# Expert weights in neighbouring rows: the layout of a mixture-of-experts load and its matching transposes

## The chip, the cores and the metric

The kernel runs on one core of one Trainium2 chip. The metric is device time in microseconds of one launch: for the kernel before, the median of three runs is 1463.88 us (1462.59 to 1464.76). A core has TensorE (PE, with its weight loads listed apart as PEld), VectorE (DVE), ScalarE (ACT), GpSimd (POOL) and SyncE (SP), which here only issues transfers; the transfers run on 16 DMA engines. All data is float32, partly in the rounded form `fp32r`, in which TensorE takes one pass.

## The reference, cut to what matters

One inference step of a two-layer decoder on 264 tokens (256 of a prompt, 8 of a decoding batch). Each layer ends in a mixture of 16 experts, of which every token uses two:

```
def moe(h, router_w, router_bias, w_gate, w_up, w_down):   # h: 264 x 1024
    ...                                     # router: two experts of one group per token, gate 264 x 16
    a = silu(einsum('td,edf->tef', t, w_gate)) * einsum('td,edf->tef', t, w_up)   # w_gate, w_up: 16 x 1024 x 512
    a = a * gate[..., None]
    return einsum('tef,efd->td', a, w_down)                                       # w_down: 16 x 512 x 1024
```

The sum over `d` (1024) and over `f` (512) may be taken in any order, as long as both factors use the same one. The other parts (gated MLP with chunked mixing, differential attention over a paged cache, layer norms, conditioning) are not touched.

## The kernel before

TensorE contracts over the 128 partitions, so 1024 input rows are 8 blocks of 128 and 512 inner rows are 4. Before, a block is 128 neighbouring rows of the weight: row `k*128 + p` lies on partition `p` in block `k`.

Weights come through a ring of six slots of 16 KB per partition (`wring`, L170). In `moe_loads` (L956) SP issues three transfers of 2 MB per expert: gate, up and down, into slots 0 to 2 for even experts and 3 to 5 for odd ones (L971 to L975, and L991 in the loop). A transfer waits only until its slot was read: gate and up until TensorE used their parts (`part_used`), down until its result is in (`pj_done`). So the ring runs up to two experts ahead of TensorE.

The MoE of layer `l` (`moe`, L558, on TensorE) goes in these stages:

- Router, sort. The tokens lie as rows in three tiles, each split into a rounded high part and a rest (`thi`, `tlo`, L247). The sort (L606 to L610) gathers them by expert: for two halves and eight column blocks `c`, six matmuls each take 128 columns of a token tile as weights and a 0/1 matrix `pickR` as moving operand (264 columns). That is 96 weight loads of 128 columns per layer. ScalarE empties each group into `xg` (L1225), after it has split the first expert's weights (`high`, L1222).
- Experts (`step`, L651). For each expert TensorE runs 48 matmuls of 512 columns for gate and up (`part`, L627), with the tokens as weights and the rounded halves of the expert's weights as moving operands; then the 64 small matmuls of the down projection of the expert before (`down`, L646), whose weights come from `wring`; then it turns the product `atok` (tokens by 512) into `aT` with four transposes of 128 columns each (L663, recorded as L422). ScalarE rounds the weights (`high`, L1215), VectorE takes the rest (`low`, L1673) and forms the product (L1709).
- After the experts a matrix product puts the results back in token order (L689).

In the attention stage VectorE reduces the scores of a sequence over the pages (L1883, L1909): the score tile has the 16 head halves innermost, so neighbours of a sum lie 64 bytes apart; the reductions at L1819 and L1544 read neighbouring elements.

The order of the work is written out by hand on every engine; there is no scheduler. The paths `more_sp` and `more_pe` (L930, L694) serve experts with more than 128 tokens and do not run with these inputs. In the profile all matmuls of the helper `group` stand at L391, of `small` at L422 (transposes) and L425, and all transfers of the helper `load` at L890.

Of the kernel before, what the change touches and what calls it, by code (L numbers as in the profile page):

```python
# [33 lines left out]
P = 128  # L34
D = 1024
C = D // P
TP = 256
NB = 8
T = TP + NB
# [4 lines left out]
FB = FE // P  # L44
# [96 lines left out]
@contextmanager  # L141
def turns(eng, count, per):

    before = {t: t.n for t in per}
    with eng.Fori(0, count) as i:
        for t, k in per.items():
            t.turn = i * k
        yield i
    for t, k in per.items():
        assert t.n - before[t] == k, (t.sem, t.n - before[t], k)  # L150
        t.turn = None
        t.n = before[t] + k * count


def build(nc, a, o):
    with ExitStack() as ctx:
# [6 lines left out]
        def rounded(name, of, first, n):  # L163

            return nc.alloc_sbuf_tensor_at(name, [P, n], F32R, offset=place[of] + 4 * first)[:, :]
# [69 lines left out]
        atok = flatB[:, 512:1024]  # L235
# [13 lines left out]
        pickR = rounded("pickR", "tokB", 0, 3 * SLOT_N).rearrange("p (j n) -> p j n", n=SLOT_N)  # L249
# [58 lines left out]
        def before(l, n):  # L308

            if (l, n) in ((1, 7), (1, 8)):  # L310
                return l, n - 1
            return (l, n - 2) if n >= 2 else (l - 1, n + 10)
# [49 lines left out]
        def _(pe):  # L362
# [10 lines left out]
            def operand():  # L373

                pe.wait_ge(op_ready, op.add())
# [5 lines left out]
            def group(rows, n, pairs, before=lambda j: None):  # L381

                k = banks[0]
                banks[0] += 1
                if k >= NBANK:

                    pe.wait_ge(pj_evac, g.value(NBANK - 1))
                out = pj[k % NBANK][0:rows, 0:n]
                for j, (lhsT, rhs) in enumerate(pairs):
                    before(j)  # L390
                    m = pe.matmul(out, lhsT, rhs, start=(j == 0), stop=(j == len(pairs) - 1))  # L391
                m.then_inc(pj_done, 1)
                g.add()
# [12 lines left out]
            def small(parts):  # L406

                if b.n >= 2:

                    pe.wait_ge(tb_evac, b.value(1))  # L410
                bank = tb[b.n % 2]
                for (rows, c0, n), fn in parts:
                    m = fn(bank[0:rows, c0:c0 + n])
                m.then_inc(tb_done, 1)
                b.add()
# [5 lines left out]
            def tr(src, rows=P):  # L421
                return lambda dst: pe.transpose(dst, src, ident[0:rows, 0:rows])  # L422
# [74 lines left out]
            def ada_turn(l, n):  # L497

                pe.wait_ge(pj_evac, row_group[l, n])
                small([((P, 16 * c, NR), mm(mrow(l, n)[:, c * P:(c + 1) * P], group_sum)) for c in range(4)])  # L500
                at[f"turn{l}_{n}"] = b.n
# [56 lines left out]
            def moe(l):  # L558
# [47 lines left out]
                for half in range(2):  # L606
                    operand()
                    for c in range(C):
                        group(P, T, [(x[j][:, c * P:(c + 1) * P], pickR[:, j, half * T:(half + 1) * T])
                                     for j in (2, 0, 1) for x in (thi, tlo)])  # L610
                    if l == 0 and half == 0:
                        ada_turn(1, 0)
# [5 lines left out]
                def part(q, slot):  # L618

                    pe.wait_ge(lo_ready, lo.add())
                    hi, low = whi[q], quarter(wlo, q, slot)
                    for k in range(4):
                        c = 4 * (q % 2) + k
                        for n, (x, w) in enumerate(((xhi, hi), (xhi, low), (xlo, hi))):
                            m = pe.matmul(gu[q // 2][:, :], x[:, c, :], w[:, k, :],  # L627
                                          start=(c == 0 and n == 0), stop=(c == C - 1 and n == 2))
                    m.then_inc(part_used, 1)
                    used.add()  # L630
# [20 lines left out]
                def step(s, behind=True, turn=0):  # L651


                    pe.wait_ge(xe_ready, xn.add())
                    for q in range(4):
                        part(q, s + q // 2)
                    loads[s] += 16
                    loads[s + 1] += 16
                    if behind:
                        down(s + 2, turn)  # L660

                    pe.wait_ge(a_ready, an.add())
                    small([((P, f * P, P), tr(atok[:, f * P:(f + 1) * P])) for f in range(FB)])  # L663

                step(0, False)
                with turns(pe, 7, {g: 4, b: 2, an: 2, xn: 2, lo: 8, used: 8}) as i:
# [13 lines left out]
                for k in range(NK):  # L680
                    n = P if k < NK - 1 else LAST
# [197 lines left out]
        def _(sp):  # L879
# [50 lines left out]
            def more_sp(l):  # L930

                m = more[l]
                sp.wait_ge(routed, l + 1)
                many = sp.value_load(starts[0:1, 3 * NE:3 * NE + 1], min_val=0, max_val=1)
                with sp.If(many):
                    sp.wait_ge(pj_evac, at[f"moe{l}_main"])
                    done = Tally(m["evac"])
                    done.add()
                    w = [a[n][l].rearrange("e (k p) n -> e p k n", p=P) for n in ("moe_w_gate", "moe_w_up", "moe_w_down")]
                    with turns(sp, NE, {done: 24}) as e:  # L940
                        for rnd in [*range(12)] * 2:
                                for b_ in range(2):
                                    if rnd < 4:
                                        src = w[b_][bass.ds(e, 1), :, :, rnd * P:(rnd + 1) * P]
                                        dst = piece[:, b_, :, :]
                                    else:
                                        src = w[2][bass.ds(e, 1), :, 2 * b_:2 * b_ + 2, (rnd - 4) * P:(rnd - 3) * P]
                                        dst = piece[:, b_, 0:2, :]

                                    sp.wait_ge(m["evac"], done.value())  # L950
                                    sp.dma_start(dst, src.rearrange("a p k n -> p (a k) n")).then_inc(m["piece"], 16)
                                done.add()
                with sp.Else():
                    sp.nop()

            def moe_loads(l):  # L956
                gate = a["moe_w_gate"][l].rearrange("e (k p) n -> e p k n", p=P)
                up = a["moe_w_up"][l].rearrange("e (k p) n -> e p k n", p=P)
                down = a["moe_w_down"][l].rearrange("e (k p) n -> e p k n", p=P)

                def parts(e, both):

                    return part_used, 4 * NE * l + 4 * e + (4 if both else 2)

                def result(e):
                    return pj_done, at[f"moe{l}"] + 2 * (e + 1)

                def step(s, e):

                    if e < NE:  # L970
                        load(s, gate[e], 0)  # L971
                        load(s + 1, up[e], 0)
                        free[s], free[s + 1] = parts(e, False), parts(e, True)
                    if e > 0:
                        load(s + 2, down[e - 1], 0, D)  # L975
                        free[s + 2] = result(e - 1)

                step(0, 0)
                step(3, 1)
                step(0, 2)  # L980
                with sp.Fori(0, 6) as i:
                    for k in range(2):
                        s = 3 - 3 * k
                        e = i * 2 + (3 + k)

                        for slot_, src, n, (sem_, v), per in (
                                (s, gate[bass.ds(e, 1)], 512, parts(1 + k, False), 8),
                                (s + 1, up[bass.ds(e, 1)], 512, parts(1 + k, True), 8),
                                (s + 2, down[bass.ds(e - 1, 1)], D, result(k), 4)):
                            sp.wait_ge(sem_, i * per + v)  # L990
                            sp.dma_start(slot(slot_, n), src.rearrange("a p k n -> p (a k) n")).then_inc(slot_in[slot_], 16)  # L991
                for e, s in ((13, 3), (14, 0)):
                    free[s], free[s + 1], free[s + 2] = parts(e, False), parts(e, True), result(e - 1)
                step(3, 15)
                step(0, 16)
                done[0] = at[f"moe{l}"] + 2 * NE
                assert done[0] == at[f"moe{l}_main"]
                more_sp(l)
                done[0] = at[f"moe{l}_end"]

# [39 lines left out]
            for n, s in ((10, 5), (11, 2)):  # L1040
                ada(1, n, s)
            assert not at["uses"]
            moe_loads(1)


# [907 lines left out]
```

## Time and profile before

| | |
|---|---|
| median of three runs | 1463.88 us |
| the profiled execution, its own time | 1465.82 us |
| its span in the trace | 1464.1 us |
| mean granted TensorE clock | 0.902 |
| busy share: DVE, ACT, POOL | 59%, 36%, 2% |
| moved by DMA | 355.32 MB, mean 243 GB/s |

The trace covers the span; 1.7 us of the execution lie outside of it. A granted clock of 1.00 is 2.4 GHz, 0.50 is 1.2 GHz. The chain of waits follows the work that ended last back to what released it, so a stretch of it on one engine is a stretch in which that engine set the time. Lengths of single matmuls and weight loads are modelled and overlap; how fast they follow each other is read from their start times or from a stretch of the chain divided by its count.

### The profile page before, as it was taken

The numbers are of one execution on the slowest core, as the hardware profiler recorded it, in microseconds if no ns is written. First come the engines' busy times: TensorE is split into PE (matmuls) and PEld (weight loads), VectorE is DVE, ScalarE is ACT, GpSimd is POOL, SyncE is SP. The second block draws the span as 40 slices with busy tenths as digits, with TensorE's granted clock in tenths as the row PEclk, the third lists the DMA queues.
The fourth block names the chain that finished last, engine by engine and source line by source line (L and its number), as shares of the span: only waits on it lengthen the run. The fifth ranks groups of instructions, "written<-read, shape, count | busy, mean of one in ns | idle before, by whom it ended". The sixth has DMA issues, their size and how long they took to land.

```text
span 1464.1 us, 19293 instructions
## 1 busy us (share of the span) xinstructions
PE 1271.6 (87%) x7150; PEld 962.6 (66%) x7150; DVE 865.1 (59%) x1113; ACT 532.7 (36%) x613; POOL 24.9 (2%) x30
## 2 busy tenths in 40 slices
PE   4797877999999997899757989798688999999985
PEld 2695746888888885599323322226377888888864
DVE  1436474666666622744798899945666666666334
ACT  1333225555555512443111111113245555555321
POOL 2000001000000000000000000000010000000000
PEclk9899968999999997999857778888979999999988
DMA  9929532999999875544529888776309999999200
GB/s 332 386 107 344 172 116 75 353 332 337 339 335 338 297 280 181 180 142 146 193 96 322 297 307 299 284 271 228 117 0 344 340 335 337 334 334 338 105 2 30
DMA packets 143713, 355.32 MB, mean 243 GB/s; under 512 B 4706, under 2 KB 4899, under 8 KB 143652
## 3 DMA queue, kind: packets, MB, share of 16 engines
q1 hardware_dynamic: 142388, 350.91, 67.2%
q0 software_dynamic: 1264, 3.59, 0.8%
q8 instruction: 39, 0.64, 0.2%
q14 instruction: 22, 0.18, 0.0%
HBM read 351.20 MB, written 3.28 MB: 242 GB/s over the span
## 4 chain that ended last, share of the span: by engine, by line
PE 71%; DVE 19%; issue 4%; ACT 3%; SPq 2%; DMA 2%; ACTq 0%; POOL 0%; DVEq 0%
PE gu L627 24%; PE pj L391 17%; PE pj L646 16%; DVE wring L1816 4%; PE tb L425 4%; DVE tokB L1819 3%; PE tb L422 2%; PE gu L457 2%; PE pj L793 2%; DMA wring<-in_a_w_in 1%; SPq L890 1%; ACT whi L1215 1%; PE pj L491 1%; PE tb L565 1%; PE pj L402 1%
## 5 line engine op out<-in xcount | busy, mean ns | idle before, releaser
L1673 DVE TENSOR_TENSOR wlo<-wring,whi 128x2048 fp32r<-128x2048 f32 x128 | 289.9, 2288 | 111.6 <-ACT whi L1215 111.6
L1215 ACT ACTIVATE whi<-wring 128x2048 fp32r<-128x2048 f32 x128 | 244.3, 1914 | 150.0 <-PE gu L627 150.0
L646 PEld LDWEIGHTS pj<-tokB,wring 128*128 128x128 f32 x2048 | 233.5, 192 | 4.8 <-issue 2.1
L646 PE MATMUL pj<-tokB,wring 128*128 128x128 f32 x2048 | 233.9, 275 | 1.7 <-issue 1.7
L627 PE MATMUL gu<-whi,xhi 128*128 128x512 f32 x512 | 207.0, 404 | 13.7 <-DVE xlo L1699 13.7
L627 PE MATMUL gu<-wlo,xhi 128*128 128x512 f32 x512 | 203.9, 398 | 0.0
L627 PE MATMUL gu<-whi,xlo 128*128 128x512 f32 x512 | 203.7, 398 | 0.0
L1109 ACT ACTIVATE reg<-pj 128x264 f32<-128x264 f32 (+2 forms) x171 | 85.6, 512 | 312.7 <-PE pj L646 144.6
L793 PE MATMUL pj<-wring,ws 128*8 128x512 f32 x256 | 127.5, 658 | 1.0 <-DVE lamx L1895 1.0
L627 PEld LDWEIGHTS gu<-whi,xhi 128*128 128x128 f32 x512 | 97.9, 191 | 36.3 <-DVE xlo L1699 8.3
L627 PEld LDWEIGHTS gu<-whi,xlo 128*128 128x128 f32 x512 | 97.7, 191 | 22.5
L627 PEld LDWEIGHTS gu<-wlo,xhi 128*128 128x128 f32 x512 | 97.9, 191 | 21.3
L793 PEld LDWEIGHTS pj<-wring,ws 128*8 128x8 f32 x256 | 23.5, 96 | 93.4 <-issue 92.1
L1699 DVE TENSOR_TENSOR xlo<-reg,xhi 128x1024 fp32r<-128x1024 f32 x32 | 39.2, 1225 | 70.5 <-ACT xhi L1219 70.5
L391 PE MATMUL pj<-yT_rounded,wlo 128*128 128x264 f32 x256 | 75.1, 293 | 0.0
L1816 DVE TENSOR_TENSOR wring<-wring,yT 128x2048 f32<-128x2048 f32 x32 | 73.2, 2289 | 1.8 <-ACT yT L1109 1.0
L1819 DVE TENSOR_REDUCE tokB<-wring 128x32 f32<-128x2048 f32 x32 | 73.1, 2286 | 1.1
L491 PE MATMUL pj<-wring,cT 128*9 128x512 f32 x384 | 57.0, 711 | 11.3 <-issue 6.3
L1109 ACT ACTIVATE yT<-pj 128x264 f32<-128x264 f32 (+1 forms) x48 | 22.0, 460 | 111.7 <-PE pj L391 99.7
L1432 DVE TENSOR_TENSOR wlo<-wring,half_reg 128x2048 fp32r<-128x2048 f32 x14 | 32.1, 2290 | 43.1 <-ACT half_reg L1138 43.1
L1709 DVE TENSOR_TENSOR tokB<-tokB,gu 128x512 f32<-128x512 f32 x32 | 22.0, 687 | 59.5 <-PE gu L627 59.5
L391 PEld LDWEIGHTS pj<-yT_rounded,wlo 128*128 128x128 f32 x256 | 50.5, 197 | 0.0
(294 smaller groups left out, 1741.3 us busy)
## 6 DMA issues: line engine op xcount, KB each, us to landing
wring<-in_moe_w_gate SPq DMA_DIRECT2D x32, 2048.0 KB, 9.5
wring<-in_moe_w_up SPq DMA_DIRECT2D x32, 2048.0 KB, 10.3
wring<-in_moe_w_down SPq DMA_DIRECT2D x32, 2048.0 KB, 9.1
wring<-in_ada_w SPq DMA_DIRECT2D x24, 2048.0 KB, 13.3
wring<-in_cache_k SPq DMA_DIRECT2D x64, 512.0 KB, 5.0
wring<-in_cache_v SPq DMA_DIRECT2D x64, 512.0 KB, 5.0
wring<-in_a_w_in SPq DMA_DIRECT2D x4, 2048.0 KB, 20.1
wring<-in_a_w_out SPq DMA_DIRECT2D x2, 2048.0 KB, 16.8
```

Of the source, the lines that this page charges most:

```text
L391: m = pe.matmul(out, lhsT, rhs, start=(j == 0), stop=(j == len(pairs) - 1))
L425: return lambda dst: pe.matmul(dst, lhsT, rhs, start=start, stop=stop)
L491: m = pe.matmul(bank[q:q + NR, :], cT[:, k, :], w[:, k, :], start=(k < NG), stop=(k >= C - NG))
L627: m = pe.matmul(gu[q // 2][:, :], x[:, c, :], w[:, k, :], start=(c == 0 and n == 0), stop=(c == C - 1 and n == 2))
L646: m = pe.matmul(bank[:, i * P:(i + 1) * P], w[:, k, f * P:(f + 1) * P], aT[:, k, :], start=(k == 0), stop=(k == FB - 1))
L793: m = pe.matmul(out, sW[:, s, 4 * k + p, :], wring[:, slot, p * D + n * 512:p * D + (n + 1) * 512], start=(k == 0 and p == 0), stop=(k == ...
L1109: act.activation(dst, bank[0:rows, 0:n] if n < 512 or rows < P else bank[:, :].rearrange("p (f n) -> p f n", n=P), func).then_inc(pj_evac, 1)
L1215: act.activation(whi[q], quarter(wring, q, s), ACT.Copy).then_inc(hi_ready, 1)
L1673: dve.tensor_tensor(quarter(wlo, q, s), quarter(wring, q, s), whi[q].bitcast(F32), ALU.subtract).then_inc(lo_ready, 1)
L1699: dve.tensor_tensor(xlo, xg[:, :, bass.ds(first, P)], xhi.bitcast(F32), ALU.subtract).then_inc(xe_ready, 1)
L1816: link(dve.tensor_tensor(keys.rearrange("p (g n) -> p g n", g=2), keys.rearrange("p (g n) -> p g n", g=2), qbc[:, s % 2:s % 2 + 1, :].to_b ...
L1819: i = dve.tensor_reduce(sS[:, s, g0:g0 + 2, :].rearrange("p g x -> p (g x)").unsqueeze(2), keys.rearrange("p (x d) -> p x d", d=HD), AX.X, ...
```

## The change

The gate and up weights are now loaded so that partition `p` holds rows `8p` to `8p+7`, and the down weights so that it holds rows `4p` to `4p+3`. What a partition takes of a tile is then one contiguous piece of 16 KB, where before it was 8 rows of 2 KB (gate, up) or 4 rows of 4 KB (down). Block `k` of a weight tile now means the rows `8p+k` (or `4p+k`). So that the other factor has the same rows in the same block, the weight operand of the sort takes every eighth column of a token tile (a step of 32 bytes), and the transposes take every fourth column of `atok` (16 bytes), in place of 128 neighbouring columns. Every instruction stands where it stood on its engine, none is added or removed, and sizes and waits are the same; `more_sp` follows suit.

```diff
@@ sort, on TensorE (L609)
-  group(P, T, [(x[j][:, c * P:(c + 1) * P], pickR[:, j, half * T:(half + 1) * T])
+  group(P, T, [(x[j].rearrange("p (m c) -> p m c", c=C)[:, :, c], pickR[:, j, half * T:(half + 1) * T])
                for j in (2, 0, 1) for x in (thi, tlo)])
@@ step, on TensorE (L663)
-  small([((P, f * P, P), tr(atok[:, f * P:(f + 1) * P])) for f in range(FB)])
+  small([((P, f * P, P), tr(atok.rearrange("p (m f) -> p m f", f=FB)[:, :, f])) for f in range(FB)])
@@ moe_loads, on SP (L957 to L959)
-  gate = a["moe_w_gate"][l].rearrange("e (k p) n -> e p k n", p=P)
-  up = a["moe_w_up"][l].rearrange("e (k p) n -> e p k n", p=P)
-  down = a["moe_w_down"][l].rearrange("e (k p) n -> e p k n", p=P)
+  gate = a["moe_w_gate"][l].rearrange("e (p k) n -> e p k n", p=P)
+  up = a["moe_w_up"][l].rearrange("e (p k) n -> e p k n", p=P)
+  down = a["moe_w_down"][l].rearrange("e (p k) n -> e p k n", p=P)
```

## Rows read from the trace of the kernel before

**Rows 1.** The page: busy us (share) and instructions; chain by engine.

```profile
PE 1271.6 (87%) x7150; PEld 962.6 (66%) x7150; DVE 865.1 (59%) x1113; ACT 532.7 (36%) x613; POOL 24.9 (2%) x30
...
PE 71%; DVE 19%; issue 4%; ACT 3%; SPq 2%; DMA 2%; ACTq 0%; POOL 0%; DVEq 0%
```

**Rows 2.** Chain of waits, one expert of layer 0: start, us, what, count.

```profile
370.23 11.10 PE gu L627 x48
381.33 7.14 PE pj L646 x64
388.48 0.44 PE tb L422 x4
```

**Rows 3.** Windows in the loops: busy us, then clock, DMA share, GB/s.

```profile
300.00:500.00 200.00, 200.00 (x1250) 177.97 (x1249) 123.86 (x76) 111.00 (x87) 0.00 (x0) 1.00 0.95 337
1135.00:1335.00 200.00, 200.00 (x1254) 178.12 (x1253) 124.23 (x76) 109.40 (x86) 0.00 (x0) 1.00 0.94 336
```

**Rows 4.** Waits in 300:500: who for whom, us, times, longest.

```profile
ACT whi L1215 <- PE gu L627: 50.0, 44, 2.5
```

**Rows 5.** SP's timeline, transfers of one expert: start, us, what.

```profile
388.67 0.39 SPq L991 DMA_DIRECT2D wring<-in_moe_w_down  x1
394.64 0.39 SPq L991 DMA_DIRECT2D wring<-in_moe_w_gate  x1
400.04 0.39 SPq L991 DMA_DIRECT2D wring<-in_moe_w_up  x1
```

**Rows 6.** The page: transfers, KB each, median us from issue to landing.

```profile
wring<-in_moe_w_gate SPq DMA_DIRECT2D x32, 2048.0 KB, 9.5
wring<-in_moe_w_up SPq DMA_DIRECT2D x32, 2048.0 KB, 10.3
wring<-in_moe_w_down SPq DMA_DIRECT2D x32, 2048.0 KB, 9.1
```

**Rows 7.** DMA in 1340:1400, 40 slices: GB/s.

```profile
GB/s 269 341 373 401 284 360 390 321 179 360 415 418 82 16 0 0 0 0 0 0 74 287 393 415 240 11 0 0 0 0 0 0 0 0 0 0 11 0 0 16
```

**Rows 8.** Chain at the loops' ends, layer 0, then layer 1.

```profile
547.30 7.40 issue
...
1381.44 7.14 PE pj L646 x64
...
1397.97 4.37 issue
```

**Rows 9.** Sort, L391 alone, both layers: PE, PEld, clock, DMA share, GB/s.

```profile
216.00:220.70 4.70, 4.53 (x24) 4.38 (x24) 0.66 0.00 0
220.70:222.69 1.99, 0.00 (x0) 0.00 (x0) 0.97 0.00 0
222.69:226.00 3.31, 3.31 (x15) 3.31 (x16) 0.50 0.00 0
226.00:234.20 8.20, 7.51 (x59) 7.11 (x58) 1.00 0.01 2
...
1072.60:1075.80 3.20, 3.13 (x14) 3.16 (x15) 0.50 0.00 0
1075.80:1086.20 10.40, 10.40 (x84) 10.15 (x82) 1.00 0.01 2
```

**Rows 10.** Chain of waits, end of the sort of layer 0.

```profile
229.97 4.21 PE pj L391 x34
```

**Rows 11.** Timeline, weight loads for nine moving columns: start, us, engine.

```profile
214.37 1.78 PEld L425 LDWEIGHTS tb<-kst,reg 128*128 128x128 f32 x8 [1.70 <-issue]
```

**Rows 12.** VectorE reductions by line: count, ns min/median/max; contiguous, then stepped twice.

```profile
L1819 DVE TENSOR_REDUCE tokB<-wring x32: 2285/2286/2287, 725.2 to 945.8; 128x32 f32<-128x2048 f32 x32
L1544 DVE TENSOR_REDUCE sg<-stack x2: 353/353/353, 208.7 to 1068.3; 128x12 f32<-128x192 f32 x2
L1883 DVE TENSOR_REDUCE lamx<-tokB x8: 353/354/359, 769.5 to 975.4; 128x16 f32<-128x128 f32 x8
L1909 DVE TENSOR_REDUCE lamx<-tokB x8: 381/384/386, 748.5 to 951.0; 128x16 f32<-128x144 f32 x8
```

More of the change, by code:

```diff
@@ L938, in more_sp @@
                     done.add()
-                    w = [a[n][l].rearrange("e (k p) n -> e p k n", p=P) for n in ("moe_w_gate", "moe_w_up", "moe_w_down")]
+                    w = [a[n][l].rearrange(r, p=P) for n, r in (("moe_w_gate", "e (p k) n -> e p k n"), ("moe_w_up", "e (p k) n -> e p k n"),
+                                                                ("moe_w_down", "e (k p) n -> e p k n"))]
                     with turns(sp, NE, {done: 24}) as e:
```

## The prediction

> **What bounds the kernel now.** I read the page first, then the chain of waits, then windows and waits inside the two expert loops, where the weights that change are used. TensorE is busy 87% and holds 71% of the chain [rows 1]. In the loops one expert is the same three pieces each time, without a gap: 11.10 us of gate and up, 7.14 us of the down projection, 0.44 us of transposes, 18.68 us in all [rows 2]. Over 200 us of either loop TensorE is busy for all 200 at the full clock (1.00, the 2.4 GHz level) [rows 3]. The DMA engines look nearly as full: share 0.95, 337 GB/s. But that rate is set by TensorE: three tiles of 2.097 MB per 18.68 us are 337 GB/s, and SP issues one every 5.4 to 7.3 us [rows 5], when TensorE has set a slot free. Whether the transfers are late is seen from who waits for them. In the loop nobody does: ScalarE, which touches a tile first, waits for TensorE, 50.0 us in 44 waits [rows 4], and no wait in that list ends in a transfer. A gate or up tile lands 9.5 or 10.3 us after its issue [rows 6]. Its slot comes free with the second of its two quarters on TensorE, and ScalarE reads the new tile one expert later, when the first quarter is through: 18.68 - 11.10 / 4 = 15.9 us [rows 2], so some 6 us of slack are left; a down tile has more. Near the end of layer 1, with the queue running dry, single slices of 1.5 us reach 415 to 418 GB/s [rows 7]; the engines could carry more than they are asked for.
>
> **The transfers: what a faster load is worth.** 96 transfers of 2 MB change from pieces of 2 or 4 KB to pieces of 16 KB. Suppose that each landed at once: the slack would grow from 6 to 16 us, and no wait would go, as none ends in a transfer. Nor would TensorE run faster with quieter DMA: the last down projection of layer 1 runs from 1381.4 to 1388.6, where the DMA slices read 0 GB/s, and takes 7.14 us as under full load [rows 2, 7, 8]. So I cost this part at 0. The cover is the slack: it is gone once the rate falls below 337 GB/s. The loads ahead of the loop (experts 0 and 1) are issued long before the sort ends; in the sort the DMA moves 0 to 2 GB/s [rows 9], so they have landed.
>
> **The stepped weight operands: what they cost.** They stand on TensorE alone, and on the path. Per layer there are 96 weight loads in the sort and 16 x 4 = 64 in the transposes; for both layers 192 and 128. No operand of TensorE in this trace is read with a step between neighbours, so the price has to be bounded.
>
> What a load of 128 neighbouring columns costs now: eight of them, with only nine moving columns each, take 1.78 us [rows 11], 0.222 us each, shortly before the sort, whose cold stretches run at 0.50 [rows 9]; at the full clock half, 0.111. The transposes follow each other at 0.44 / 4 = 0.110 us, so they run at the weight load's pace, and all that a load grows by is seen. The sort follows at 4.21 / 34 = 0.124 us at the full clock [rows 10] and 3.31 / 15 = 0.221 at the half [rows 9]; there a load has 0.013 us to spare at the full clock and nothing at the half.
>
> Lower end: a stepped load is as quick, 0 us. Below that nothing speaks for a gain. For the upper side the nearest rows are VectorE's. Neighbouring elements cost it (2286 - 353) / (2048 - 192) = 1.04 ns each, on a fixed 353 - 200 = 153 ns. With 64 bytes between neighbours, 128 elements take 354 ns, so (354 - 153) / 128 = 1.57 ns each, and 144 take 384, 1.60 ns each [rows 12]. So the same memory, read with a step beyond what the change uses, takes one and a half times as long. It can be read in two ways:
> - 1.57 ns is what one element costs at least. A load is then 0.201 us: transposes 128 x (0.201 - 0.110) = 11.6 us; sort at the full clock 0.201 - 0.124 = 0.077 each. Of the 96 matmuls 82 run at that clock in layer 1, and 57 in layer 0 behind the stop of 1.99 us [rows 9]: 139 x 0.077 = 10.7. At the half clock 0.201 hides under 0.221. Sum 22.3 us.
> - Each element costs 1.57 - 1.04 = 0.53 ns more, 0.068 us per load: transposes 128 x 0.069 = 8.8; sort 139 x (0.179 - 0.124) = 7.6; the 29 cold ones behind a stop or in layer 1 (0.290 against 0.221) 2.0. Sum 18.4 us.
>
> In both, the first 24 matmuls of layer 0 cost nothing: TensorE then stands 1.99 us, waiting for ScalarE, busy with the first expert's weights, to empty a bank [rows 9], and they lose 1.5 us at most. In layer 1 there is no such stop. Behind the sort everything waits: ScalarE's last evacuation, the split of the first tokens, the first expert. Behind the transposes the gate and up matmuls stand in TensorE's queue; the copy of `aT` that follows them has 11.10 us of those to hide under.
>
> I take the middle, 20.3 us, since the row doesn't tell the two apart. On the profiled execution (1465.82) that gives 1486.1, on the median of the runs, 1.9 below it, 1463.88 + 20.3 = 1484.
>
> A rule speaks against the change too. The Trainium skill (SBUF — State Buffer, Door 1: The DMA port swizzle, the note on cachelines) says that memory lines are 16 bytes and that full speed needs at least two hits per line; a step of 16 or 32 bytes in float32 hits each line once. VectorE's 1.57 against 1.04 ns agrees in direction, with a factor of 1.5; the page gives no factor for TensorE. What it would give as a doubled load is the third rival below.
>
> **Rivals.**
> - Not slower: the stepped load is free, 1464. TensorE's weight side asks for one column per 0.87 ns (0.111 us for 128), while its moving side takes a column per 11.10 / 48 / 512 = 0.45 ns [rows 2]; a memory that feeds the second could serve a new line at the pace of the first. Against it stands VectorE, slower at 1.04 ns per element and yet held up. It decides from a load of at most 0.110 us on.
> - Faster, 1461: instruction fetches, which share the DMA engines, get through sooner beside fewer pieces. At the end of the loop TensorE waits 7.40 us for nothing that the profile shows in layer 0 and 4.37 in layer 1 [rows 8]; the difference of 3.0 us is the most that I can see. Against it: the expert tiles have landed by then.
> - The load doubles at either clock: 0.222 and 0.445 us. Transposes 128 x 0.112 = 14.3; sort 139 x 0.098 = 13.6; 29 cold ones x 0.224 = 6.5; the first 24 of layer 0 lose 4.1, of which 2.1 stay. Sum 36.5, so 1500. VectorE's factor of 1.5 is against it.
> - The pieces of 16 KB travel more slowly. At 300 GB/s an expert would take 6.29 MB / 300 = 20.97 us, 2.29 more than TensorE; over some 13 experts a layer 60 us, 1524. It decides below 337 GB/s; the slices at 415 and the down tiles, which have 4 KB rows and land first of the three (9.1 us), speak against.
>
> **How the numbers follow.** Forecast 0.55 (its own range 1475 to 1492); free 0.25; faster 0.06; doubled 0.10; slow pieces 0.04. A measurement of this kernel tells about 0.2% (2.9 us) from no change. Slower by more than that: 0.55 + 0.10 + 0.04 = 0.69, I say 0.68; within 0.26; faster 0.06. The range leaves out the faster case, the slow pieces and the upper part of the doubled one: 1462 to 1497.
>
> **What would show it.** The chain of the loop: transposes at 0.7 to 0.8 us instead of 0.44, with 11.10 and 7.14 unchanged, so 18.95 to 19.04 us per expert. In the sort, 0.18 to 0.20 us from matmul to matmul at the full clock, and a shorter stop in layer 0. DMA landing times shorter, the share down, no wait ending in a transfer. I am wrong if the transposes stay at 0.44 (free), if ScalarE waits for tiles (slow pieces), or if any of the three pieces of an expert gets shorter.

## The result, and the profile after

The changed kernel takes 1482.82 us (median of 4 runs, 1481.76 to 1483.21) against 1464.32 us before (4 runs): 1.0126 times as long, with a 95% interval of 1.0108 to 1.0143, or 18.5 us more. The forecast was 1484. The profiled execution took 1482.89 us with a span of 1481.1 us, 17.1 and 17.0 us more than the one before.

The page after, first the busy times, then the pieces that DMA moved and the landing times of the expert weights (us, last figure). They answer to [rows 1, 6]:

```profile
PE 1295.8 (87%) x7150; PEld 985.0 (67%) x7150; DVE 865.3 (58%) x1113; ACT 532.8 (36%) x613; POOL 24.9 (2%) x30
...
DMA packets 74081, 355.32 MB, mean 240 GB/s; under 512 B 4706, under 2 KB 4899, under 8 KB 61732
...
wring<-in_moe_w_gate SPq DMA_DIRECT2D x32, 2048.0 KB, 8.6
wring<-in_moe_w_up SPq DMA_DIRECT2D x32, 2048.0 KB, 9.3
wring<-in_moe_w_down SPq DMA_DIRECT2D x32, 2048.0 KB, 8.7
```

The same bytes go in about half the pieces (143713 before), and gate tiles land 0.9 us sooner. The work of TensorE grew by 24 us, on as many instructions. Where it grew is seen in the chain of waits of the changed kernel (start, us, what, count): the sort of layer 0, the first expert, an expert of the loop, the sort of layer 1.

```profile
222.81 6.05 PE pj L391 x24
...
229.65 11.70 PE pj L391 x48
...
245.18 8.06 PE gu L627 x24
...
377.63 11.15 PE gu L627 x48
388.78 7.14 PE pj L646 x64
395.93 0.48 PE tb L422 x4
...
1077.45 23.44 PE pj L391 x96
...
1104.49 8.42 PE gu L627 x24
```

The same view of the kernel before, at the places that [rows 2] does not show:

```profile
238.44 7.95 PE gu L627 x24
...
1072.67 13.69 PE pj L391 x96
...
1089.96 7.22 PE gu L627 x24
```

The first expert of layer 0 starts 245.18 - 238.44 = 6.7 us later, all of it from the sort: from the first matmul behind the stop in it (222.81, before 222.69) to its end it takes 18.54 us in place of 11.48, and the short steps behind it take 0.4 less. The sort of layer 1 takes 23.44 in place of 13.69 us, 9.75 more. An expert takes 11.15 + 7.14 + 0.48 = 18.77 us in place of 18.68: 0.09 more, and some 2.8 over 32 experts. Of layer 1 the first expert's first 24 matmuls take 1.2 us more: the granted clock reads 0.50 there until 1110.0, 5.5 us into them, where before it is back at 1.00 from 1093.0, 3.0 us into them. That is 20.5 us; the profiled execution is some 3 us quicker in stages in between that the change doesn't touch, and the runs below give no sign that this belongs to it.

These differences of two traces are good to one or two microseconds. With neighbouring columns the sort of layer 1 takes 13.69 us in the trace of before but 14.43 to 14.48 in those of e1, e2, e5, e8 and e9, and the matmuls behind it 7.22 against 7.39 to 7.42. In layer 0 the stretch from that stop to the first expert is 15.7 to 15.8 us in four such traces (before, e1, e5, e7) and 17.0 in three (e2, e8, e9).

Two windows of the loops (busy PE, PEld, DVE, ACT, POOL, then granted clock, DMA share, GB/s) and the longest wait in the first, for [rows 3, 4]:

```profile
300.00:500.00 200.00, 200.00 (x1226) 176.63 (x1225) 123.67 (x75) 109.28 (x85) 0.00 (x0) 1.00 0.89 333
1145.00:1345.00 200.00, 200.00 (x1228) 176.68 (x1227) 120.34 (x74) 111.92 (x86) 0.00 (x0) 1.00 0.89 337
```

```profile
ACT whi L1216 <- PE gu L627: 50.1, 43, 2.6
```

TensorE is still busy without a gap and still waited for. The DMA share is 0.89 instead of 0.95 at nearly the same rate (333 and 337 GB/s, before 337 and 336), and nobody was waiting for the transfers.

How fast the sort's matmuls follow each other, from the timeline of the changed kernel (start, us, engine), in layer 0. The first two stand in a stretch at the half clock, the last two in one at the full clock; the windows under them show that (PE, PEld, clock):

```profile
217.31 0.45 PE L391 MATMUL pj<-pickR,thi 128*128 128x264 f32 x1
217.55 0.44 PE L391 MATMUL pj<-pickR,tlo 128*128 128x264 f32 x1
...
221.12 0.40 PE L391 MATMUL pj<-pickR,thi 128*128 128x264 f32 x1
221.36 0.40 PE L391 MATMUL pj<-pickR,tlo 128*128 128x264 f32 x1
```

```profile
216.50:219.00 2.50, 2.50 (x12) 2.50 (x11) 0.50 0.00 0
219.50:222.00 2.50, 2.50 (x12) 2.50 (x11) 1.00 0.00 0
```

0.24 us at either clock, where before it was 0.221 and 0.124 [rows 9, 10]. The clock no longer matters to the sort: the read of the stepped columns sets its pace, 0.241 / 128 = 1.88 ns per column. In layer 0 the stop of 1.99 us that stood behind the first 24 matmuls [rows 9] has shrunk: they end some 1.6 us later, and the next group starts at 222.81, where it started at 222.69.

### The profile page after: what moved, and what is told of

It is laid out like the page before. It is cut to its first block, busy times and chain, and to the rows that moved or that the text cites. A ratio compares the mean times of both kernels' runs of the same rounds, so it can differ in the third digit from the quotient of the medians.

```text
span 1481.1 us, 19293 instructions
## 1 busy us (share of the span) xinstructions
PE 1295.8 (87%) x7150; PEld 985.0 (67%) x7150; DVE 865.3 (58%) x1113; ACT 532.8 (36%) x613; POOL 24.9 (2%) x30
## 4 chain that ended last, share of the span: by engine, by line
PE 71%; DVE 19%; issue 4%; ACT 3%; SPq 2%; DMA 2%; ACTq 0%; POOL 0%; DVEq 0%
PE gu L627 24%; PE pj L391 18%; PE pj L646 15%; DVE wring L1817 4%; PE tb L425 4%; DVE tokB L1820 3%; PE tb L422 2%; PE gu L457 2%; PE pj L793 2%; DMA wring<-in_a_w_in 1%; SPq L890 1%; ACT whi L1216 1%; PE pj L491 1%; PE pj L402 1%; DVE wlo L1433 1%
## 5 line engine op out<-in xcount | busy, mean ns | idle before, releaser
L391 PE MATMUL pj<-yT_rounded,wlo 128*128 128x264 f32 x256 | 74.9, 293 | 0.0
L391 PEld LDWEIGHTS pj<-yT_rounded,wlo 128*128 128x128 f32 x256 | 50.3, 196 | 0.0
## 6 DMA issues: line engine op xcount, KB each, us to landing
wring<-in_a_w_in SPq DMA_DIRECT2D x4, 2048.0 KB, 19.9
```

## The experiments

The sum was right, but its two large terms were not: the sort cost 16.5 us where I had 9.6 to 10.7, the transposes about 3 where I had 8.8 to 11.6. So the questions were whether the parts add up to the whole, and why the same kind of operand costs 0.13 us per load in one place and 0.01 in the other.

**e1: the loads alone.** Sort and transposes back to neighbouring columns.

```diff
-  group(P, T, [(x[j].rearrange("p (m c) -> p m c", c=C)[:, :, c], pickR[...])
+  group(P, T, [(x[j][:, c * P:(c + 1) * P], pickR[...])
...
-  tr(atok.rearrange("p (m f) -> p m f", f=FB)[:, :, f])
+  tr(atok[:, f * P:(f + 1) * P])
```

> Only the loads are changed; sort and transposes take neighbouring columns as before, so the inner rows of the two factors don't match (the result is not the reference's). If the transfers were never on the path, 1464 us as before (within 3 us), chain of one expert 11.10 + 7.14 + 0.44 us, DMA landing about 1 us shorter. Rival: the longer pieces themselves cost or give time (the attention stage of the changed profile was 3 us shorter, the first experts colder); then 1461 or less, or 1467 or more.

Measured: 1465.0 us (10 runs) against 1464.82 of the kernel before, ratio 1.000 (0.9991 to 1.001). One window of its loop, columns as above:

```profile
300.00:500.00 200.00, 200.00 (x1245) 177.74 (x1244) 122.74 (x75) 112.25 (x87) 0.00 (x0) 1.00 0.90 340
```

The layout of the loads is worth nothing, to a tenth of a per cent. The transfers need less of the engines' time (0.90) at the same rate, which TensorE sets.

**e2: the transposes alone.** Gate, up and the sort as before; down weights and transposes changed.

```diff
-  gate = a["moe_w_gate"][l].rearrange("e (p k) n -> e p k n", p=P)      # up alike
+  gate = a["moe_w_gate"][l].rearrange("e (k p) n -> e p k n", p=P)
...
-  group(P, T, [(x[j].rearrange("p (m c) -> p m c", c=C)[:, :, c], pickR[...])
+  group(P, T, [(x[j][:, c * P:(c + 1) * P], pickR[...])
```

> Only the down weights and the four transposes are changed (step of 16 bytes); gate, up and sort as before. Changed profile read as it stands: 0.09 us more per expert (0.48 for the transposes, 11.15 for gate and up), 32 times, so about 1467 us. The prediction's price (a load of 0.18 to 0.20 us) would give 1473 to 1476.

Measured: 1466.66 us (10 runs), ratio 1.0022 (1.0009 to 1.0036), 1.8 us (1.3 to 5.3) over the 1464.82 of before, where the rows of the changed kernel gave 2.8, and about a fifth of the price I had put on the transposes. An expert in its chain:

```profile
366.97 7.14 PE pj L646 x64
374.12 0.48 PE tb L422 x4
374.59 11.15 PE gu L627 x48
```

**e3: the sort alone.** Gate, up and the sort changed; down weights and transposes as before.

```diff
-  down = a["moe_w_down"][l].rearrange("e (p k) n -> e p k n", p=P)
+  down = a["moe_w_down"][l].rearrange("e (k p) n -> e p k n", p=P)
...
-  tr(atok.rearrange("p (m f) -> p m f", f=FB)[:, :, f])
+  tr(atok[:, f * P:(f + 1) * P])
```

> Only gate, up and the sort are changed (step of 32 bytes); down and transposes as before. Changed profile read as it stands: 0.241 us per matmul of the sort at either clock, +6.7 us in layer 0 and +9.8 in layer 1, so 1464 + 16.5 = about 1480 us. If the transposes carry more than their rows show (by delays elsewhere), less: 1475.

Measured: 1482.14 us (4 runs), ratio 1.0119 (1.0102 to 1.0136), so 17.3 us (14.9 to 19.9), where the rows of the changed kernel gave 16.5. Its sort of layer 1, then that of e1:

```profile
1078.41 23.41 PE pj L391 x96
```

```profile
1071.51 14.44 PE pj L391 x96
```

With e2 that makes 1.41%; the whole change has 1.26% (1.08 to 1.43). Within these bounds the parts add up, and nearly all of it is the sort.

**e4: a step of 16 bytes in the sort,** as the transposes have. Gate and up in two pieces of 8 KB per partition, so that the product stays the same; the rest as in e3.

```diff
-  gate = a["moe_w_gate"][l].rearrange("e (p k) n -> e p k n", p=P)      # up alike
+  gate = a["moe_w_gate"][l].rearrange("e (h p f) n -> e p h (f n)", p=P, f=4)
...
-  x[j].rearrange("p (m c) -> p m c", c=C)[:, :, c]
+  x[j].rearrange("p (h m f) -> p h m f", h=2, f=4)[:, c // 4, :, c % 4]
```

> As e3, but gate and up keep two pieces of 8 KB per partition and the sort takes every fourth column of a half (step of 16 bytes in place of 32). Theory 1, the price hangs on the step and is small at 16 bytes: 0.12 to 0.13 us per matmul at the full clock, 1464 to 1468 us. Theory 2, it hangs on the instruction (a rounded matmul pays for any step, a transpose doesn't): 0.24 us per matmul as in e3, 1480 us.

Measured: 1482.64 us (4 runs), ratio 1.0123 (1.0106 to 1.014). A piece of its chain, the second half of the sort:

```profile
229.33 11.40 PE pj L391 x48
```

11.40 / 48 = 0.237 us. My first theory, that 16 bytes is a cheap step, fell: the step is as dear as 32 bytes. So the difference must lie in what sort and transposes do differently.

**e5: a step of 8 bytes in the sort,** with four pieces of 4 KB: as e4 with `f=2`, `h=4`.

> As e4 with four pieces of 4 KB and a step of 8 bytes in the sort: every 16 bytes of memory then hold two columns that are wanted. Theory 1, the price is that of touching a new 16-byte line per column: no price with two hits, 0.122 us per matmul at the full clock and 0.221 at the half, 1464 us. Theory 2, any operand whose columns are not neighbours is read at a lower rate: 0.237 us per matmul as with 16 bytes, 1482 us.

Measured: 1464.82 us (10 runs) against 1464.80, ratio 0.9996 (0.9982 to 1.001). The sort's two parts in its chain:

```profile
222.03 4.64 PE pj L391 x24
...
227.46 6.02 PE pj L391 x48
```

6.02 / 48 = 0.125 us. So not every step is paid for: the price sets in between 8 bytes (two wanted columns in 16 bytes) and 16 (one). A price on each new line of 16 bytes would do that; no run has another pattern, such as 12 bytes, that would tell it from a price on the step's length. At 8 bytes the load hides again beside the moving side. This version has pieces twice as long as before for gate and up and leaves the product as it is, at the old time; it doesn't beat the kernel before, since there is nothing to win on the transfers.

**e6: a step of 32 bytes in the transposes.** The changed kernel; half of the columns are not those of `atok`.

```diff
-  tr(atok.rearrange("p (m f) -> p m f", f=FB)[:, :, f])
+  tr(flatB[:, 512:1536].rearrange("p (m f) -> p m f", f=2 * FB)[:, :, f])
```

> The changed kernel, with the transposes reading every eighth column (32 bytes) of atok and the 512 columns behind it, in place of every fourth of atok (the result is not the reference's). Theory A, a transpose reads stepped columns at 0.12 us per load whatever the step: 0.48 us per four, 1483 us. Theory B, the transposes were cheap because 16 bytes is the last cheap step for them: about 0.24 us per load, 0.9 to 1.0 us per four, 1483 + 32 x 0.45 = 1497 us.

Measured, one run: 1483.51 us; an expert in its chain:

```profile
378.50 11.16 PE gu L627 x48
389.66 7.14 PE pj L646 x64
396.80 0.44 PE tb L422 x4
```

Transposes stay cheap at 32 bytes too, at the 0.44 of neighbouring columns, so neither theory's figure was met; at 16 bytes they were a hair dearer (0.48). The gate and up matmuls behind them take 11.15 to 11.16 us at either step, in place of 11.10.

**e7 and e8: stepped columns in the down matmuls,** plain float32 matmuls that are neither rounded nor transposes, in the kernel before. The output columns come in another order.

```diff
-  m = pe.matmul(bank[...], w[:, k, f * P:(f + 1) * P], aT[:, k, :], ...)
+  m = pe.matmul(bank[...], w[:, k, :].rearrange("p (m f) -> p m f", f=8)[:, :, f], aT[:, k, :], ...)      # e7
+  m = pe.matmul(bank[...], w[:, k, :].rearrange("p (h m f) -> p h m f", h=4, f=2)[:, f // 2, :, f % 2], aT[:, k, :], ...)      # e8
```

> The kernel before, with only the weights of the 2048 down matmuls read at every eighth column (32 bytes), so that output columns come in another order (the result is not the reference's). These are plain float32 matmuls, neither rounded nor transposes. If the rounded type is what pays: 0.112 to 0.125 us per matmul, 64 in 7.14 to 8 us, at most 1490 us. If any matmul pays and only transposes don't: 0.24 us, 64 in 15.4 us, 1464 + 32 x 8.2 = about 1730 us. If the price is the load's time added to the matmul's: 0.35 us, 1950 us.

> As e7 with every second column (8 bytes), two hits per 16 bytes (the result is not the reference's). With the price on the line: 7.14 us per 64 as before, 1464 us. With the price on any step: as e7.

Measured, one run each: e7 1719.03 us, e8 1479.23. An expert of the loop in the chain of e7, then of e8:

```profile
364.11 11.16 PE gu L627 x48
375.27 15.10 PE pj L646 x64
```

```profile
376.99 11.17 PE gu L627 x48
388.15 7.53 PE pj L646 x64
```

e7: 15.10 / 64 = 0.236 us per load. So neither the rounded type nor the sort is special: the plain float32 matmul pays as the rounded one does. 1464 + 32 x (15.10 - 7.14) gives 1719, as measured. e8 was expected at the old 7.14 and took 7.53, 0.118 per load against 0.112: 8 bytes are nearly free, not quite, where the load sets the pace; 32 x 0.39 are 12.5 of the 14.4 us by which this run was longer than the 1464.80 of e5's comparison. In the sort, with 0.013 us to spare, that can't be seen.

**e9: small transposes with a step of 32 bytes,** in the kernel before. In the attention stage eight transposes of 8 partitions follow each other; they move only 8 columns, so what is seen is the load. The results come in another order.

```diff
-  tr(osb[0:H, c * P:(c + 1) * P], H)
+  tr(osb[0:H, :].rearrange("p (m c) -> p m c", c=C)[:, :, c], H)
```

> The kernel before; only the 64 small transposes of the attention results (8 partitions, 128 columns as weights, only 8 moving columns, so nothing on the moving side to hide under) read every eighth column (32 bytes), so that the results come in another order (the result is not the reference's). At the full clock eight neighbouring-column loads of this kind take 0.57 us with the last one's own 0.14, 0.062 us each. Theory, a transpose's load touches each column once and a new line costs about 0.94 ns, as half of the 0.24 us of a plain matmul's load: 0.12 us each, eight in 0.84 plus the longer last one, about 1.0 us. Rival, transposes are not slowed by a step at all: 0.57 us as before. Either way the total stays at 1464 to 1468 us.

The timeline (start, us, engine) of the kernel before and of e9, eight loads at the full clock (granted 1.00 in both stretches):

```profile
865.06 0.57 PEld L422 LDWEIGHTS tb<-kst,ws 8*128 8x128 f32 x8 [1.10 <-issue]
```

```profile
869.97 0.95 PEld L422 LDWEIGHTS tb<-kst,ws 8*128 8x128 f32 x8 [1.10 <-issue]
```

By line, a single load's own length went from 0.137 to 0.199 us, so the spacing is (0.57 - 0.137) / 7 = 0.062 before and (0.95 - 0.199) / 7 = 0.107 in e9. The step does slow a transpose's load, from 0.062 to 0.107 us. These loads have 8 partitions, those of the loop 128. Plain matmuls with few moving columns, just ahead of the sort of the kernel before and at the half clock, show no difference of that kind between 128 partitions and 16 (of the 16, one column is taken 128 times):

```profile
205.00 0.93 PEld L425 LDWEIGHTS tb<-key,kst 128*128 128x128 f32 x4
...
206.47 0.92 PEld L425 LDWEIGHTS tb<-kst,ncol 16*128 16x128 f32 x4
```

The total of this one run was 1471.84 us, outside of what was expected; 3.7 us of that it had already lost at the experts of layer 0, ahead of the edit, and I don't read it as an effect.

## Why the prediction was right, and where it was not

- **The transfers at nothing: right.** e1 shows it with a ratio of 1.000. What carried the argument was that no wait in the loop ended in a transfer [rows 4] and that the rate was TensorE's own (337 GB/s for 18.68 us); the share of 0.95 [rows 3] read by itself would have promised a gain.
- **The direction of the step: right, from VectorE's rows.** Neither of the two readings had the size. The dear load takes 0.236 to 0.241 us, 1.84 to 1.88 ns per column, against 1.57 and 1.40 in my readings. It is about twice the 0.111 us of neighbouring columns, as the third rival had it at the full clock, but not at the half: that rival's 0.445 us was wrong. The Trainium skill's rule of two hits per 16-byte line (SBUF — State Buffer, Door 1: The DMA port swizzle) agrees with e4 and e5: 16 and 32 bytes cost the same within 2% (0.237 and 0.241 us), 8 bytes nothing in the sort.
- **"The transposes [...] run at the weight load's pace, and all that a load grows by is seen": wrong.** This is the step that failed. I had taken 0.110 us between transposes for the load's pace because the load of a matmul takes 0.111 [rows 11]. A transpose's load takes 0.062 (e9's comparison). The 0.110 is set by the 128 moving columns of the identity, and the trace of before could have shown it: near its end, at the half clock (the last two lines), eight transposes with 8 columns as weights take nearly as long as eight with 128.

```profile
1452.65 1.87 PE L422 MATMUL tb<-kst,xT 128*8 128x128 f32 x8 [7.54 <-DVE xT L1473]
1454.53 1.97 PE L422 MATMUL tb<-kst,xT 128*128 128x128 f32 x8
...
1452.65:1454.50 1.85, 1.85 (x8) 0.85 (x8) 0.68 (x1) 0.00 (x0) 0.00 (x0) 0.50 0.00 0
1454.53:1456.40 1.87, 1.87 (x8) 1.53 (x8) 1.37 (x2) 0.00 (x0) 0.00 (x0) 0.50 0.00 0
```

Stepped by 32 bytes the load takes 0.107, which still fits under 0.110 (e6); by 16 bytes, as in the change, the transposes follow at 0.48 / 4 = 0.12, so a little is seen. So the term of 8.8 to 11.6 us measured 1.8 us in e2.

- **"At the half clock 0.201 hides under 0.221": wrong in outcome.** The load takes 0.24 us at the half clock too, so the cold matmuls of the sort lost 0.02 each. The sort's term, 9.6 to 10.7 us, became 16.5 by the two traces and 17.3 in e3, mainly because each of the 139 matmuls at the full clock lost 0.241 - 0.124 = 0.117 us, which makes 16.3, in place of 0.055 to 0.077.
- **The stop in layer 0 takes up the first group's loss: right.** It shrank as forecast.
- **The signs that the prediction set itself: three came out otherwise.** The transposes took 0.48 us, not 0.7 to 0.8, close to the 0.44 that was to mean "I am wrong"; an expert took 18.77, not 18.95 to 19.04. The sort's matmuls followed at 0.241 us, not 0.18 to 0.20. The signs on the transfers held: landing sooner, share down, no wait for them.
- The two misses, 6 to 7 us too little and some 8 too much, nearly cancel. That 1484 lies so close to 1482.82 is luck.

What stays open: why a transpose's load is quicker than a matmul's, and by about the same factor with and without a step; its 0.062 us was seen on 8 partitions only. That a plain matmul reads each column twice would fit 0.062 to 0.111 and 0.107 to 0.237, but no run here shows it.

## What to carry to other kernels

Before a layout is changed for longer DMA pieces, look for a wait that ends in a transfer; a DMA share near one means little when the queue is paced by the engine it feeds. Where float32 weights of a matmul have to be read with a step, keep two wanted columns per 16 bytes, a step of 8 (a split into `(h p f)` with `f=2` gives that and here still doubles the piece), and put larger steps only where a transpose does the reading under a full moving side. And price an operand from a row of the same kind of instruction, with so few moving columns that the load is seen: the pace of a pair says only which of its two sides is slower.

## What the runs showed of the hardware

- A matmul's weight load of 128 float32 columns takes 0.111 us at the full clock with neighbours (nine moving columns, kernel before), 0.118 with a step of 8 bytes (e8), 0.237 with 16 (e4), 0.236 to 0.241 with 32 (e7, the changed kernel). The 0.241 is the same at the half clock and the full one. The first figure is (1.86 - 0.97) / 8, from eight and sixteen such loads of the kernel before (granted clock 1.00):

```profile
34.98 0.97 PEld L425 LDWEIGHTS tb<-kst,reg 128*128 128x128 f32 x8 [1.61 <-issue]
...
38.76 1.86 PEld L425 LDWEIGHTS tb<-kst,reg 128*128 128x128 f32 x16 [0.86 <-issue]
```

- A transpose's weight load of 8 partitions by 128 columns takes 0.062 us with neighbours and 0.107 with a step of 32 bytes (e9 and the kernel before). Four transposes of 128 by 128 take 0.44 us with neighbours and with 32 bytes (e6), 0.48 with 16 (e2).
- Pieces of 16 KB were not the quickest to land: by the median of one trace each, gate tiles land after 9.5 us in pieces of 2 KB, 7.9 in 4 KB (e5), 7.6 in 8 KB (e4), 8.6 in 16 KB. None of this moves the end here.
